# The meta tokens' share of the attention output: a matmul over 16 rows, or over 128 rows of which 112 are zeros

## The chip, the cores and the metric

The kernel runs on one core of one Trainium2 chip. The metric is the device time of one execution in microseconds (us). The five engines are named as in the profile: PE is TensorE, the matrix engine, with its weight loads listed apart as PEld; DVE is VectorE, ACT is ScalarE, POOL is GpSimd and SP is SyncE, which issues most of the DMAs.

## The reference, cut to what matters

One layer: 16 learned meta tokens are put ahead of 512 tokens of width 1024; one input projection feeds four heads of differential attention (values 128 wide) and eight heads of stick-breaking attention (values 64 wide); an output projection, a mixture of 16 experts and a norm follow. The part that the change touches is the weighted sum of the values, over all keys, the meta tokens' keys among them:

```python
h = jnp.concatenate([meta, x], axis=1)          # 16 + 512 rows
w = probs(qb1, k1) - lam * probs(qb2, k2)       # differential heads: weights over the keys
return jnp.einsum('bhqk,bhkd->bhqd', w, vf)
...
a = jnp.where(mask, jnp.exp(log_a), 0.0)        # stick-breaking heads
return jnp.einsum('bhqk,bhkd->bhqd', a, vf)
```

## The kernel before

Every engine has its own program, written out by hand; semaphores tie them together. The attention is cut into 48 units, a unit being one head and one block of 128 queries: units 0 to 31 are the eight stick-breaking heads (two heads take turns, block by block), units 32 to 47 the four differential heads. The list EVENTS, made by timeline(), sets the order on every engine. While a group of heads is worked on, PE also computes the input projection of the next group, in small pieces called steps; in the last group of heads it has the first part of the output projection instead. For unit u the list holds: score(u), half of the steps that belong there, turn(u-1), the other half, mix(u-1).

- score(u) multiplies queries and keys: L1690, over 64 rows (the width of a head). A stick-breaking head then adds a mask (L1695, 128 rows). Scores of two stick-breaking heads are made together, at the even unit; a differential unit makes its own. So behind mix(u-1) on PE stands a score when unit u+1 is even or differential, and a projection step otherwise.
- ACT, DVE and POOL make the weights of the unit from the scores.
- turn(u) transposes the weights, block of keys by block of keys, into PSUM (L1713), and the 16 meta columns last (L1715). ACT copies them into the tile `turned` (L978, and L980 for the meta rows), a part of attn_buf.
- mix(u) sums over the blocks of keys: t+1 matmuls over 128 rows for query block t (L1727), and one matmul for the meta tokens (L1728), which has 16 rows: `turned[0:META]` against `v_meta`. Its end releases ACT, which takes the result out of PSUM (L988 to L995). All operands here are float32, and the trace holds two records, a weight load and a matmul each, for every such matmul.

In L1580 to L1582 (mm3) stand the projections: three matmuls over 128 rows each. `v_meta` is written by ACT (L909), once for each of the four groups of heads; `v_meta` holds two groups in turn.

At its start POOL fills constants with memsets, iotas and selects; each counts up the semaphore consts, and CONSTS is the number of all of them. PE and DVE wait for it at unit 0, and POOL ahead of L697. In POOL's queue the constants stand behind ten small DMA issues and ahead of L685, where POOL makes the low half of the second piece of weights.

Of the kernel before, what the change touches and what calls it, by code (L numbers as in the profile page):

```python
# [6 lines left out]
ACT = mybir.ActivationFunctionType  # L7
# [6 lines left out]
P = 128  # L14
# [4 lines left out]
META = 16  # L19
# [15 lines left out]
LOGITS = GROUPS + EXPERTS  # L35
REL_LO = -(KEYS - 1)
REL_N = KEYS - 1 + P
CONSTS = 18
OVERFLOW = 7


# [71 lines left out]
def group_of(unit):  # L113
    sb, h, _ = unit
    return h // 4 if sb else 2 + h // 2
# [69 lines left out]
def hybrid_layer(nc, x, meta_tokens, rel_table, attn_norm, w_in, lambda_q1, lambda_k1, lambda_q2, lambda_k2,  # L185
# [17 lines left out]
    with ExitStack() as ctx:  # L203
        def sb(name, shape, dt=F32):
            return ctx.enter_context(nc.sbuf_tensor(name, shape, dt))

        def psum(name, shape):
            return ctx.enter_context(nc.psum_tensor(name, shape, F32))

        def sem(name):  # L210
            return ctx.enter_context(nc.semaphore(name))
# [13 lines left out]
        k_t = pool_buf[:, 4 * TOK:].rearrange("p (g b t) -> p g b t", g=2, b=2)  # L225
        v_buf = sb("v_buf", [P, 2 * TT * 256])
        v = v_buf[:, :].rearrange("p (g t n) -> p g t n", g=2, t=TT)
        v_meta = sb("v_meta", [META, 2, 256])

        attn_buf = sb("attn_buf", [P, 3 * PIECE])  # L230

# [8 lines left out]
        turned = attn_buf[:, behind:behind + 5 * P]  # L240
# [53 lines left out]
        PO = psum("PO", [P, 512])  # L294
# [60 lines left out]
        consts = sem("consts")  # L355
# [142 lines left out]
        def wait_used(eng, n):  # L498

            if n < IN_PIECES:  # L500
                outs_of = [o for o, (g, kind, _) in enumerate(OUTS) if 3 * g + PIECE_OF[kind] == n]
                eng.wait_ge(proj_ps, outs_of[-1] + 1)
            elif n < HEAD_PIECES:
                eng.wait_ge(wout_ps, TT * (n - IN_PIECES + 1))
            else:
                eng.wait_ge(piece_used, 2 * (n - HEAD_PIECES + 1))
# [128 lines left out]
        def _(pool):  # L635
# [26 lines left out]
            zero_rows = bias[:, :, :].rearrange("p a b -> p (a b)")[:, 0:D]  # L662
            pool.memset(zero_rows, 0.0).then_inc(consts, 1)
            pool.memset(chosen_x[:, TT, :], 0.0).then_inc(consts, 1)
            pool.wait_ge(consts, 7)
            pool.affine_select(out=ident_b[:, :], in_=ident_b[:, :], compare_op=ALU.not_equal, fill=1.0, base=0,
                               pattern=[[-1, P]], channel_multiplier=1).then_inc(consts, 1)

# [26 lines left out]

            pool.wait_ge(consts, CONSTS)
            pool.dma_start(token_of_slot.rearrange("(p c) o -> p (c o)", p=P), zero_i[:, :]).then_inc(st_zero, 16)  # L697
# [138 lines left out]
        def _(act):  # L836
# [56 lines left out]
            def empty(o):  # L893
                g, kind, i = OUTS[o]
                if kind not in ON_ACT:
                    return
                act.wait_ge(proj_ps, o + 1)

                if g >= 2:
                    act.wait_ge(mix_ps, UNITS_OF_GROUP[g - 1])  # L900
                bank = PJ[:, o % 2, :]
                if kind == "q":
                    scale = HD ** -0.5 if PROJ[g][0] else -(HD ** -0.5)
                    ins = act.activation(q_t[:, g % 2, i, :], bank, ACT.Copy, scale=scale)
                elif kind == "v":
                    ins = act.activation(v[:, g % 2, 2 * i:2 * i + 2, :], bank.rearrange("p (a n) -> p a n", a=2),
                                         ACT.Copy)
                else:
                    ins = act.activation(v_meta[:, g % 2, :], bank[0:META, 0:256], ACT.Copy)  # L909
                ins.then_inc(proj_act, 1)  # L910

            def mixed_copy(n):
# [9 lines left out]
            for ev in EVENTS:  # L922
                if ev[0] == "step":
                    _, o, s = ev
                    g, kind, i = OUTS[o]

                    if s in (0, 3) and o in BEGINS:
                        split_hi(BEGINS[o] + 1, (s // 3,))
                    if s == STEPS_OF[kind] - 1:
                        empty(o)  # L930
# [40 lines left out]
                elif ev[0] == "turn":  # L971
                    u = ev[1]
                    _, _, t = UNITS[u]
                    act.wait_ge(turned_ps, u + 1)
                    if u >= 1:

                        act.wait_ge(mix_ps, u)
                    act.activation(turned[:, 0:P * (t + 1)], TX[:, 0:P * (t + 1)], ACT.Copy).then_inc(turned_ok, 1)  # L978
                    src = TX[0:META, 384:512] if t < 3 else PO[0:META, 384:512]
                    act.activation(turned[0:META, 4 * P:5 * P], src, ACT.Copy).then_inc(turned_ok, 1)  # L980
                else:
                    u = ev[1]
                    sbk, head, t = UNITS[u]
                    act.wait_ge(mix_ps, u + 1)

                    if sbk:
                        at = TOK + HD * head
                        act.activation(junk[:, 0:HD], PO[:, 0:HD], ACT.Square,  # L988
                                       accum_out=head_ss[:, t, 4 + head:5 + head]).then_inc(head_sq, 1)
                        act.activation(rows[:, t, at:at + HD], PO[:, 0:HD], ACT.Copy).then_inc(mix_ok, 1)  # L990
                    else:
                        at = 2 * HD * head
                        act.activation(junk[:, :], PO[:, 0:2 * HD], ACT.Square, scale=row_inv[:, u % 2, 0:1],
                                       accum_out=head_ss[:, t, head:head + 1]).then_inc(head_sq, 1)
                        act.activation(rows[:, t, at:at + 2 * HD], PO[:, 0:2 * HD], ACT.Copy,  # L995
                                       scale=row_inv[:, u % 2, 0:1]).then_inc(mix_ok, 1)
# [148 lines left out]
        def _(dve):  # L1145
# [76 lines left out]
            def score(u):  # L1222
                sbk, head, t = UNITS[u]
                off = TOK - P * (t + 1)
                if sbk:
# [4 lines left out]
                    if u == 0:  # L1230
                        dve.wait_ge(consts, CONSTS)

# [342 lines left out]
        def _(pe):  # L1575
# [95 lines left out]
            def score(u):  # L1671
# [10 lines left out]
                if u == 0:  # L1682
                    pe.wait_ge(consts, CONSTS)
                seen = META + P * (t + 1)
# [32 lines left out]
            def mix(u):  # L1717
                sbk, head, t = UNITS[u]
                g = group_of(UNITS[u])
                width = HD if sbk else 2 * HD  # L1720
                c = slice(width * (head % 4), width * (head % 4) + width) if sbk else slice(
                    width * (head % 2), width * (head % 2) + width)
                pe.wait_ge(turned_ok, 2 * (u + 1))
                if u >= 1:
                    pe.wait_ge(mix_ok, u)
                for b in range(t + 1):
                    pe.matmul(PO[:, 0:width], turned[:, P * b:P * b + P], v[:, g % 2, b, c], start=(b == 0), stop=False)  # L1727
                pe.matmul(PO[:, 0:width], turned[0:META, 4 * P:5 * P], v_meta[:, g % 2, c], start=False,  # L1728
                          stop=True).then_inc(mix_ps, 1)

            def wait_bank(kind, n):
# [36 lines left out]
            for ev in EVENTS:  # L1768
                if ev[0] in ("norm_sb", "norm_df") or ev[0] == "step" and ev[1] < 2:
                    continue  # L1770
                {"step": step, "score": score, "turn": turn, "mix": mix, "mixed_turn": mixed_turn,
                 "wout": wout}[ev[0]](*ev[1:])
# [42 lines left out]
            for b in range(TT):  # L1815
                behind = PO[:, (b + 1) * EXPERTS:n_rank].rearrange("p (t n) -> p t n", n=EXPERTS)
                last = pe.matmul(behind, ones[:, :], chosen_x[:, b:b + 1, :].to_broadcast([P, TT - b, EXPERTS]),
                                 start=False, stop=(b == TT - 1))
            last.then_inc(rank_ps, 1)

            for c in range(2):
                pe.wait_ge(at_slot_ok, c + 3)
                for t in range(TT):
                    last = pe.matmul(TX[:, 0:2 * EXPERTS], at_slot[:, c, t, :], named[:, :, c, t, :],
                                     start=(c == 0 and t == 0), stop=(c == 1 and t == TT - 1))
# [171 lines left out]
```

## Time and profile before

| what | value |
|---|---|
| median of 3 runs | 674.44 us (674.24 to 674.73) |
| the profiled execution | 675.97 us, of which the traced span is 674.4 us |
| PE busy | 622.8 us, 92% of the span |
| DVE, ACT, POOL busy | 444.1 us, 420.2 us, 105.6 us |
| attention with the rest of the projection | about 65 to 305 us of the span |
| output projection, routing | about 305 to 360 us |
| experts | about 360 to 645 us |

The span begins with the program's first instruction and ends with its last. A matmul's end is modelled, so that the starts of matmuls and of weight loads, and the distances between them, say more than their durations. Weight loads overlap matmuls: the load for the next matmul runs while the one ahead of it is computed.

### The profile page before, as it was taken

The numbers are of one execution on the slowest core, as the hardware profiler recorded it, in microseconds if no ns is written. First come the engines' busy times: TensorE is split into PE (matmuls) and PEld (weight loads), VectorE is DVE, ScalarE is ACT, GpSimd is POOL, SyncE is SP. The second block draws the span as 40 slices with busy tenths as digits, with TensorE's granted clock in tenths as the row PEclk, the third lists the DMA queues.
The fourth block names the chain that finished last, engine by engine and source line by source line (L and its number), as shares of the span: only waits on it lengthen the run. The fifth ranks groups of instructions, "written<-read, shape, count | busy, mean of one in ns | idle before, by whom it ended". The sixth has DMA issues, their size and how long they took to land.

```text
span 674.4 us, 10411 instructions
## 1 busy us (share of the span) xinstructions
PE 622.8 (92%) x3509; PEld 519.2 (77%) x3509; DVE 444.1 (66%) x591; ACT 420.2 (62%) x790; POOL 105.6 (16%) x148
## 2 busy tenths in 40 slices
PE   2999999999999998988936999999999999999994
PEld 1898898889889976766835788888888888888761
DVE  3621343325324555564484899999999999999946
ACT  4613555555464556543533788888888888888735
POOL 7210332212110000000015011111001111110044
PEclk9999999999999999999966999999999999999998
DMA  9972542211011221008547899999999999999346
GB/s 239 338 225 81 183 156 85 80 63 50 15 63 63 80 79 63 1 0 308 192 163 184 280 381 401 399 399 398 399 397 399 398 399 399 399 400 402 121 145 262
DMA packets 67686, 153.28 MB, mean 227 GB/s; under 512 B 3628, under 2 KB 15948, under 8 KB 67648
## 3 DMA queue, kind: packets, MB, share of 16 engines
q1 hardware_dynamic: 58672, 122.23, 50.4%
q0 software_dynamic: 8976, 30.54, 12.3%
q8 instruction: 23, 0.38, 0.2%
q14 instruction: 15, 0.12, 0.1%
HBM read 136.48 MB, written 17.62 MB: 229 GB/s over the span
## 4 chain that ended last, share of the span: by engine, by line
PE 83%; DVE 6%; DMA 4%; ACT 4%; issue 2%; SPq 0%; POOLq 0%; DVEq 0%; POOL 0%; ACTq 0%
PE S L1580 12%; PE S L1582 12%; PE S L1581 12%; PE PJ L1580 10%; PE PJ L1581 9%; PE PJ L1582 9%; PE PO L1727 4%; PE S L1690 3%; PE PO L1728 3%; PE PJ L1834 2%; PE TX L1713 2%; DMA raw<-in_w_in_dram 2%; DVE w_lo L1158 1%; PE S L1962 1%; PE TX L1788 1%
## 5 line engine op out<-in xcount | busy, mean ns | idle before, releaser
L1580 PE MATMUL S<-w_hi,act_hi 128*128 128x512 f32 x384 | 153.6, 400 | 4.5 <-ACT act_hi L1031 2.1
L1582 PE MATMUL S<-w_hi,act_lo 128*128 128x512 f32 x384 | 150.7, 393 | 0.0
L1581 PE MATMUL S<-w_lo,act_hi 128*128 128x512 f32 x384 | 150.4, 392 | 0.0
L1486 DVE TENSOR_TENSOR w_lo<-raw,w_hi 128x1024 fp32r<-128x1024 f32 x90 | 108.7, 1222 | 7.3 <-ACT w_hi L1072 3.0
L1072 ACT ACTIVATE w_hi<-raw 128x1024 fp32r<-128x1024 f32 x90 | 95.4, 1060 | 19.0 <-PE S L1582 19.0
L1580 PEld LDWEIGHTS S<-w_hi,act_hi 128*128 128x128 f32 x384 | 72.8, 190 | 19.7 <-ACT act_hi L1031 2.4
L1582 PEld LDWEIGHTS S<-w_hi,act_lo 128*128 128x128 f32 x384 | 72.6, 189 | 15.5
L1581 PEld LDWEIGHTS S<-w_lo,act_hi 128*128 128x128 f32 x384 | 72.9, 190 | 14.2
L1580 PE MATMUL PJ<-w_hi,act_hi 128*128 128x256 f32 (+1 forms) x224 | 76.9, 343 | 6.6 <-DVE w_lo L1158 2.9
L1237 DVE TENSOR_TENSOR_SCAN attn_buf<-attn_buf 128x144 f32<-128x144 f32 (+3 forms) x32 | 27.4, 858 | 70.7 <-ACT attn_buf L962 70.7
L1581 PE MATMUL PJ<-w_lo,act_hi 128*128 128x256 f32 (+1 forms) x224 | 72.0, 321 | 0.0
L1582 PE MATMUL PJ<-w_hi,act_lo 128*128 128x256 f32 (+1 forms) x224 | 71.8, 321 | 0.0
L1158 DVE TENSOR_TENSOR w_lo<-raw,w_hi 128x1024 fp32r<-128x1024 f32 x38 | 49.9, 1328 | 27.2 <-ACT w_hi L858 27.1
L1580 PE MATMUL PJ<-act_hi,w_hi 128*128 128x264 f32 (+1 forms) x192 | 65.8, 343 | 0.0
L1582 PE MATMUL PJ<-act_hi,w_lo 128*128 128x264 f32 (+1 forms) x192 | 61.7, 321 | 0.0
L1581 PE MATMUL PJ<-act_lo,w_hi 128*128 128x264 f32 (+1 forms) x192 | 61.6, 321 | 0.0
L1580 PEld LDWEIGHTS PJ<-w_hi,act_hi 128*128 128x128 f32 x224 | 44.0, 197 | 14.3 <-issue 8.8
L1072 ACT ACTIVATE w_hi<-attn_buf 128x1024 fp32r<-128x1024 f32 x44 | 46.7, 1062 | 11.1 <-PE S L1582 11.1
L858 ACT ACTIVATE w_hi<-raw 128x1024 fp32r<-128x1024 f32 x40 | 41.3, 1054 | 17.6 <-PE PJ L1582 9.9
L1486 DVE TENSOR_TENSOR w_lo<-attn_buf,w_hi 128x1024 fp32r<-128x1024 f32 x44 | 51.1, 1216 | 0.0
L766 POOL DMA_DIRECT2D slot_rows<-rows x15 | 8.6, 572 | 244.1 <-DVE rows L1471 244.1
L1582 PEld LDWEIGHTS PJ<-w_hi,act_lo 128*128 128x128 f32 x224 | 44.1, 197 | 2.8
(235 smaller groups left out, 1077.2 us busy)
## 6 DMA issues: line engine op xcount, KB each, us to landing
raw<-in_w_down_dram SPq DMA_DIRECT2D x31, 1024.0 KB, 13.8
attn_buf<-in_w_gate_dram SPq DMA_DIRECT2D x16, 1024.0 KB, 13.8
raw<-in_w_in_dram SPq DMA_DIRECT2D x12, 1024.0 KB, 12.0
raw<-in_w_gate_dram SPq DMA_DIRECT2D x9, 1024.0 KB, 12.2
raw<-in_w_up_dram SPq DMA_DIRECT2D x9, 1024.0 KB, 12.0
attn_buf<-in_w_up_dram SPq DMA_DIRECT2D x8, 1024.0 KB, 13.5
v_buf<-in_w_up_dram SPq DMA_DIRECT2D x8, 1024.0 KB, 13.5
slot_rows<-rows POOLq DMA_DIRECT2D x15, 512.0 KB, 7.0
```

The costliest lines, as they stand in the source:

```text
L858: act.activation(w_hi[:, 2 * (n % 2) + half, :], raw_half(n, half), ACT.Copy).then_inc(piece_hi, 1)
L1072: act.activation(w_hi[:, 2 * (n % 2) + half, :], raw_half(m, half), ACT.Copy).then_inc(piece_hi, 1)
L1158: dve.tensor_tensor(w_lo[:, b, :], raw_half(n, half), w_hi[:, b, :].bitcast(F32), ALU.subtract).then_inc(piece_lo, 1)
L1237: dve.tensor_tensor_scan(stick[:, u % 2, off:KEYS][:, ::-1], keep, keep, 1.0, ALU.mult, ALU.bypass).then_inc(stick_ok, 1)
L1486: dve.tensor_tensor(w_lo[:, b, :], raw_half(m, half), w_hi[:, b, :].bitcast(F32), ALU.subtract).then_inc(piece_lo, 1)
L1580: pe.matmul(dst, lh, rh, start=start, stop=False)
L1581: pe.matmul(dst, lh, rl, start=False, stop=False)
L1582: return pe.matmul(dst, ll, rh, start=False, stop=stop)
L1690: last = pe.matmul(score_tile(n + m, t)[:, c], q_t[r:r + HD, g % 2, b, P * t:P * t + P], k_t[r:r + HD, g % 2, b, c], start=True, stop=not ...
L1713: pe.transpose(TX[:, P * b:P * b + P], w[:, META + P * b:META + P * b + P], ident[:, :])
L1727: pe.matmul(PO[:, 0:width], turned[:, P * b:P * b + P], v[:, g % 2, b, c], start=(b == 0), stop=False)
L1728: pe.matmul(PO[:, 0:width], turned[0:META, 4 * P:5 * P], v_meta[:, g % 2, c], start=False, stop=True).then_inc(mix_ps, 1)
```

## The change

The meta rows' matmul takes all 128 rows of `turned` and of `v_meta`. For that `v_meta` has 128 partitions in place of 16, and POOL sets both tiles to zero once, ahead of its other constants; the 16 rows in use are written as before. CONSTS grows from 18 to 20, and ACT waits for it before it writes `v_meta` for the first time.

```diff
-CONSTS = 18
+CONSTS = 20
...
-        v_meta = sb("v_meta", [META, 2, 256])
+        v_meta = sb("v_meta", [P, 2, 256])
...
+            pool.memset(turned[:, 4 * P:5 * P], 0.0).then_inc(consts, 1)
+            pool.memset(v_meta[:, :, :], 0.0).then_inc(consts, 1)
-            pool.wait_ge(consts, 7)
+            pool.wait_ge(consts, 9)
...
-                    ins = act.activation(v_meta[:, g % 2, :], bank[0:META, 0:256], ACT.Copy)
+                    if g == 0:
+                        act.wait_ge(consts, CONSTS)
+                    ins = act.activation(v_meta[0:META, g % 2, :], bank[0:META, 0:256], ACT.Copy)
...
-                pe.matmul(PO[:, 0:width], turned[0:META, 4 * P:5 * P], v_meta[:, g % 2, c], start=False,
+                pe.matmul(PO[:, 0:width], turned[:, 4 * P:5 * P], v_meta[:, g % 2, c], start=False,
                           stop=True).then_inc(mix_ps, 1)
```

No instruction of PE, ACT, DVE or SP changes its place. On POOL two memsets are put in among the constants. Its program there, before:

```order
26 L663 MEMSET attn_buf 128x1024
27 L664 MEMSET chosen_x 128x16
28 L666 AFFINE_SELECT ident_b<-ident_b 128x128
29 L669 AFFINE_SELECT future_b<-future_b 128x128
30 L672 AFFINE_SELECT before<-before 128x128
```

And with the change (lines are numbered two to four higher from here on):

```order
26 L663 MEMSET attn_buf 128x1024
27 L664 MEMSET chosen_x 128x16
28 L665 MEMSET attn_buf 128x128
29 L666 MEMSET v_meta 128x512
30 L668 AFFINE_SELECT ident_b<-ident_b 128x128
31 L671 AFFINE_SELECT future_b<-future_b 128x128
32 L674 AFFINE_SELECT before<-before 128x128
```

Everything behind the two memsets on POOL moves two places back; nothing else moves.

## Rows read from the trace of the kernel before

**Rows 1.** The page: the span, and TensorE's busy time, share and instructions.

```profile
span 674.4 us, 10411 instructions
PE 622.8 (92%) x3509; PEld 519.2 (77%) x3509; DVE 444.1 (66%) x591; ACT 420.2 (62%) x790; POOL 105.6 (16%) x148
```

**Rows 2.** Busy time by stretch, with granted clock and DMA share.

```profile
core 0: us, PE busy (x) PEld busy (x) DVE busy (x) ACT busy (x) POOL busy (x), PEclk, DMA share, GB/s
65.00:245.00 180.00, 179.29 (x1295) 156.94 (x1294) 71.11 (x113) 95.99 (x314) 32.36 (x47) 1.00 0.23 79
245.00:305.00 60.00, 55.49 (x305) 42.20 (x304) 33.04 (x86) 32.52 (x104) 0.68 (x2) 1.00 0.11 40
343.00:367.00 24.00, 8.72 (x35) 6.86 (x36) 15.01 (x57) 4.14 (x7) 7.76 (x8) 0.51 0.40 127
```

**Rows 3.** All of L1727 and L1728: durations ns (min/median/max), starts, forms.

```profile
L1727 PE MATMUL PO<-v_buf,attn_buf x240: 217/275/378, 69.5 to 304.0; 128*128 128x64 f32 x80, 128*128 128x128 f32 x40
L1728 PE MATMUL PO<-v_meta,attn_buf x96: 270/294/373, 69.8 to 304.4; 16*128 16x64 f32 x64, 16*128 16x128 f32 x32
```

**Rows 4.** Weight loads in order of time (start, us): a mix, then a score.

```profile
119.74 0.64 PEld L1727 LDWEIGHTS PO<-v_buf,attn_buf 128*128 128x128 f32 x5
120.45 0.29 PEld L1728 LDWEIGHTS PO<-v_meta,attn_buf 16*128 16x128 f32 x2
120.81 0.75 PEld L1690 LDWEIGHTS S<-pool_buf 64*128 64x128 f32 x8
```

**Rows 5.** Weight loads in order of time: a mix, then a projection step.

```profile
124.80 0.74 PEld L1727 LDWEIGHTS PO<-v_buf,attn_buf 128*128 128x128 f32 x6 [0.47 <-ACT attn_buf L980]
125.61 0.29 PEld L1728 LDWEIGHTS PO<-v_meta,attn_buf 16*128 16x128 f32 x2
125.98 0.19 PEld L1580 LDWEIGHTS PJ<-act_hi,w_hi 128*128 128x128 f32 x1
```

**Rows 6.** Matmuls in order of time, the same place.

```profile
125.62 0.43 PE L1728 MATMUL PO<-v_meta,attn_buf 16*128 16x64 f32 x2
125.98 0.50 PE L1580 MATMUL PJ<-act_hi,w_hi 128*128 128x512 f32 x1
126.32 0.40 PE L1581 MATMUL PJ<-act_lo,w_hi 128*128 128x512 f32 x1
126.55 0.39 PE L1582 MATMUL PJ<-act_hi,w_lo 128*128 128x512 f32 x1
```

**Rows 7.** Weight loads in order of time: a mix of a differential head, then a score.

```profile
211.41 0.31 PEld L1727 LDWEIGHTS PO<-v_buf,attn_buf 128*128 128x128 f32 x2
211.84 0.29 PEld L1728 LDWEIGHTS PO<-v_meta,attn_buf 16*128 16x128 f32 x2
212.25 0.30 PEld L1690 LDWEIGHTS S<-pool_buf 64*128 64x128 f32 x4
```

**Rows 8.** Weight loads: from a projection step into a mix.

```profile
81.59 0.19 PEld L1581 LDWEIGHTS PJ<-w_lo,act_hi 128*128 128x128 f32 x1
81.71 0.19 PEld L1582 LDWEIGHTS PJ<-w_hi,act_lo 128*128 128x128 f32 x1
81.83 0.54 PEld L1727 LDWEIGHTS PO<-v_buf,attn_buf 128*128 128x128 f32 x4
```

**Rows 9.** Weight loads: from 128 rows to 32 rows, early in the program.

```profile
36.21 0.19 PEld L1582 LDWEIGHTS PJ<-w_hi,act_lo 128*128 128x128 f32 x1
36.54 0.09 PEld L1656 LDWEIGHTS TX<-attn_buf,rel_sb 32*4 32x4 f32 x2
```

**Rows 10.** The chain that ended last, in order of time, 281.8 to 291 us.

```profile
281.85 0.41 PE PO L1728 x2
282.26 0.71 PE S L1690 x4
...
289.48 0.68 DVE rows L1310
290.16 0.48 DVE attn_buf L1246
```

**Rows 11.** POOL in order of time, around its constants.

```profile
10.30 1.03 POOL L663 MEMSET attn_buf<- 128x1024 f32 x1
...
13.29 0.25 POOL L680 IOTA over_ids<- 128x112 f32 x1
24.84 2.40 POOL L685 TENSOR_TENSOR w_lo<-raw,w_hi 128x1024 fp32r<-128x1024 f32 x1 [11.30 <-ACT w_hi L858]
```

**Rows 12.** ACT in order of time: the first copy into v_meta.

```profile
40.87 0.37 ACT L909 ACTIVATE v_meta<-PJ 16x256 f32<-16x256 f32 x1 [3.63 <-PE PJ L1582]
```

## The prediction

> **What bounds the kernel now.** The page comes first: PE is busy for 92% of a span of 674.4 us, the other engines for two thirds at most [rows 1]. A share over the whole program says nothing of one stage, so the second view is the table of stretches. From 65 to 245 us PE is busy for 179.29 of 180 us at the full granted clock; from 245 to 305 us for 55.49 of 60 us [rows 2]. These two stretches hold all of L1727 and L1728 [rows 3], so nearly all that PE saves there should come off the end: what follows (output projection, routing, experts) starts when PE has got through it.
>
> "Busy" hides what matters here, since a modelled matmul lasts about 0.28 us and overlaps the next. So the third view is PE's weight loads one by one, by their starts. Inside a mix they follow each other at (0.64 - 0.19) / 4 = 0.11 us [rows 4] or (0.74 - 0.19) / 5 = 0.11 us [rows 5]: each load runs under the matmuls ahead of it. From a projection step into a mix, 128 rows to 128 rows, the distance is 0.12 us, as between two loads of the step (81.59, 81.71, 81.83) [rows 8]: another kind of matmul costs nothing. But into L1728, with 16 rows, and out of it there are holes: the load waits until the matmul ahead is nearly through. The same happens where a 32-row matmul follows a 128-row one (36.21 to 36.54, 0.33 us where 0.12 is usual) [rows 9]. So it is the change in the number of rows that costs, not the line.
>
> **The change, part by part.** L1728 keeps its columns, its two records per unit and its place; with 128 rows its loads are like those of L1727, 0.19 us long against 0.18, at a distance of 0.11 us that both forms show [rows 4, 5]. Its extra rows add nothing that I can see: a matmul's time goes by its columns, 64 or 128 here as before [rows 3]. What goes away are the holes, and they differ by what stands behind the mix. By the order of the events, 15 stick-breaking units have a projection step behind them, 17 a score; of the 16 differential units 14 have a score behind them and the last two transposes, whose holes I leave out, since other engines end the wait there.
>
> *Stick-breaking, a step behind (15).* The first L1728 load was due at 124.80 + 6 x 0.11 = 125.46 and came at 125.61 [rows 5]: 0.15 us. Without holes the first load of L1580 would come two places later, at 125.68, and came at 125.98. There is a second part: the matmuls L1580 and L1581 stand 0.34 us apart, L1581 and L1582 0.23 us [rows 6], because the first has to wait for its own load. Undisturbed, a matmul starts some 0.06 to 0.12 us behind its load (half a distance, or a whole one), so L1580 at 125.74 to 125.80 and L1581 0.23 us later, at 125.97 to 126.03, in place of 126.32. That is 0.29 to 0.35 us; I take 0.33, nearer to the short matmuls ahead of it. 15 x 0.33 = 4.95 us.
>
> *Stick-breaking, a score behind (17).* The score has 64 rows. The hole out of L1728 (second load about 120.56, next 120.81) [rows 4] stays, since 128 to 64 is a change as well. No row of this trace shows 128 to 64 without a wait on something else; the bounds are the 0.25 us from 16 to 64 rows and the 0.33 us from 128 to 32 [rows 4, 9], which both come to a load about 0.2 us behind the start of the last matmul (a 256-wide matmul there, a 64-wide one here). I take no difference. Left is the hole into L1728: due at 119.74 + 5 x 0.11 = 120.30, came at 120.45 [rows 4], 0.15 us, of which some 0.01 goes in the rhythm of the pair: 0.14. 17 x 0.14 = 2.4 us.
>
> *Differential (16).* Matmuls are 128 wide and the hole is deeper: due at 211.41 + 2 x 0.12 = 211.65, came at 211.84 [rows 7], 0.19 us. Two of the 16 mixes are not on the chain that sets the end: from the score at 282.26 it goes through DVE and ACT to 290.16 and passes by the mix between [rows 10], and likewise about 264 us. 14 x 0.19 = 2.65 us.
>
> *What is added.* Two memsets on POOL: one of 128x1024 took 1.03 us [rows 11], so half and an eighth of that, together about 0.65 us (2.1 us if size were no matter). POOL's constants end at 13.54 us, and its next work starts at 24.84 us, after 11.30 us of waiting for ACT [rows 11]: that wait hides it. Without this cover it would be 0.65 us late into L685, with its successor's low half of the weights. ACT's new wait stands ahead of its copy at 40.87 us [rows 12], when the constants have been done for some 26 us; queued behind it would be ACT's next split of weights, and PE waits for that. Both cost nothing.
>
> *Sum:* 4.95 + 2.4 + 2.65 = 10.0 us. The profiled execution took 675.97 us, so the like of it 666.0; the median of the runs is 1.5 us below that one, so 674.44 - 10.0 = **664.4 us**. All behind 305 us starts earlier by the same amount, the loads of expert weights too, as they are released by PE's and DVE's progress.
>
> **The rivals.**
>
> *The holes stay.* If what holds a load back were that it addresses rows which a matmul in flight uses, 128 rows after 128 would have to wait as well, and the change would be worth nothing: 674.4 us. Against it stand the distances of 0.11 us inside L1727 and 0.12 us into it [rows 4, 8]. The Trainium skill has this rule (TensorE: Matmul & The Clock Gate, What overlaps and what doesn't): a weight load overlaps matmuls in flight only when its row group differs. By that rule the sum would be nil and by the rows it is 10.0 us; the trace disagrees with it for equal rows. Chance 0.03.
>
> *128 to 64 rows costs more than 16 to 64.* The slower end: 31 scores stand behind a mix, so an extra 10.0 / 31 = 0.32 us at each would eat all, and 0.4 us would give 676.8. It would be more than any change of rows in the trace costs. Chance 0.02; half of it, 0.1 us at each, gives 667.5.
>
> *The saving is partly absorbed.* From 245 us on PE waits for 4.5 of 60 us [rows 2], and DVE and ACT lie close behind it. If the eleven mixes there (the units from 37 on) give nothing, 9 of the 14 counted go: 10.0 - 1.7 = 8.3, 666.1 us; with 0.29 for the step units and 0.12 for the score units as well, 4.35 + 2.05 + 5 x 0.19 = 7.35, 667.1 us. Should waits for ACT eat half of all, 669.4 us. Chance 0.12 for less than 7 us.
>
> *The clock's return moves.* From 343 to 367 us the mean granted clock is 0.51, the level of 1.2 GHz: PE is busy for 8.72 of 24 us there, waiting for routing [rows 2]. It may come back to 2.4 GHz sooner or later with respect to PE's work; at full speed that work would take about half of its 8.72 us, so no more than some 4 us hang on it, and I give it 1 us to both sides.
>
> **How the numbers follow.** The forecast with its bounds has 0.80: from 7.1 us gained (absorption as above, with some of the clock) to 11.9 us (0.35, 0.15 and 0.20 us in all 48 units, 11.0, and 0.9 from the clock): 662.5 to 667.3 us. Outside it, 0.12 for less than that but still faster, 0.03 for more, 0.03 for nothing and 0.02 for slower. A measurement of this kernel tells 0.2%, 1.35 us, from no change. Faster 0.95, same 0.03, slower 0.02.
>
> **What the profile of the changed kernel would show.** The loads of the meta line have 128 rows and follow the last load of the line ahead (L1727 before) at 0.11 us; behind them a step's load follows at 0.11 to 0.12 us, and its first two matmuls stand 0.23 us (512 wide) or 0.12 us (256 wide) apart. A score's load still comes about 0.2 us behind the start of the last meta matmul. The stretch from 65 us to the last mix, 240 us now, is 9 to 10 us shorter, and the experts take what they took. The prediction is wrong if the 0.15 us hole into the meta line is still there, if the load of a score comes later than 0.25 us behind its matmul, or if waits of PE for ACT and DVE grow by what the holes gave back.

## The result and the profile after

The changed kernel takes 668.58 us (median of 6 executions, 666.81 to 670.73), the kernel before 674.59 us beside it (6 executions, 673.98 to 675.87): a ratio of 0.9911, 95% interval 0.9885 to 0.9937. It is faster by 6.0 us where 10.0 were forecast, and lies 1.3 us above the top of the range. The holes went nearly as forecast; the total did not follow.

The page of the changed kernel, the lines that answer to [rows 1] (its lines are numbered four higher from mm3 on, so L1732 is the meta line and L1731 the line ahead of it):

```profile
span 666.1 us, 10414 instructions
PE 614.2 (92%) x3509; PEld 514.8 (77%) x3509; DVE 444.4 (67%) x591; ACT 420.1 (63%) x790; POOL 106.3 (16%) x150
```

Weight loads of the changed kernel, a mix with a score behind it, the place of [rows 4]:

```profile
115.02 0.86 PEld L1731 LDWEIGHTS PO<-v_buf,attn_buf 128*128 128x128 f32 x6
115.81 0.30 PEld L1732 LDWEIGHTS PO<-v_meta,attn_buf 128*128 128x128 f32 x2
116.18 0.52 PEld L1694 LDWEIGHTS S<-pool_buf 64*128 64x128 f32 x6
```

The last load of L1731 starts at 115.02 + 0.86 - 0.19 = 115.69, the first of the meta line 0.12 us later: the hole into it is gone. The second meta load is at 115.92 and the score's at 116.18, 0.26 us behind it: the hole before the score is still there, as deep as the 0.25 us of before. 128 to 64 rows costs what 16 to 64 did.

The same of a mix with a projection step behind it, loads first and matmuls second, the place of [rows 5, 6]:

```profile
120.17 0.74 PEld L1731 LDWEIGHTS PO<-v_buf,attn_buf 128*128 128x128 f32 x6 [0.47 <-ACT attn_buf L984]
120.84 0.30 PEld L1732 LDWEIGHTS PO<-v_meta,attn_buf 128*128 128x128 f32 x2
121.06 0.19 PEld L1584 LDWEIGHTS PJ<-act_hi,w_hi 128*128 128x128 f32 x1
```

```profile
120.89 0.39 PE L1732 MATMUL PO<-v_meta,attn_buf 128*128 128x64 f32 x2
121.09 0.47 PE L1584 MATMUL PJ<-act_hi,w_hi 128*128 128x512 f32 x1
121.40 0.39 PE L1585 MATMUL PJ<-act_lo,w_hi 128*128 128x512 f32 x1
```

Both holes are gone (0.12 and 0.11 us). But the first two matmuls of the step stand 0.31 us apart, not 0.23. The kernel before showed this already, behind another short matmul of 128 rows (L1695, the score's mask), where no hole is:

```profile
122.00 0.48 PE L1580 MATMUL PJ<-act_hi,w_hi 128*128 128x512 f32 x1
122.31 0.40 PE L1581 MATMUL PJ<-act_lo,w_hi 128*128 128x512 f32 x1
```

A differential unit in the changed kernel, the place of [rows 7]:

```profile
203.00 0.31 PEld L1731 LDWEIGHTS PO<-v_buf,attn_buf 128*128 128x128 f32 x2
203.23 0.30 PEld L1732 LDWEIGHTS PO<-v_meta,attn_buf 128*128 128x128 f32 x2
203.66 0.30 PEld L1694 LDWEIGHTS S<-pool_buf 64*128 64x128 f32 x4
```

0.23 us for two loads, no hole. To sum up, I set each matmul of the one trace against the same matmul of the other and read how far it moved from just before a mix to behind it. Mixes are numbered like the units, from 0. The 17 stick-breaking mixes ahead of a score moved what follows by 0.131 to 0.140 us, the 15 ahead of a step by 0.273 to 0.291 us, the differential ones by 0.185 to 0.191 us, but for the very last, mix 47, with 0.34 us. Two of these gains, 0.18 and 0.16 us, were lost again behind mixes 40 and 44, the two that the chain passes by. From the first mix to mix 46 PE gains 8.8 us, with mix 47 9.1 us.

POOL in the changed kernel, around its constants, the place of [rows 11]:

```profile
11.27 0.29 POOL L665 MEMSET attn_buf<- 128x128 f32 x1
11.42 0.61 POOL L666 MEMSET v_meta<- 128x512 f32 x1
...
13.61 0.25 POOL L682 IOTA over_ids<- 128x112 f32 x1
24.26 4.75 POOL L687 TENSOR_TENSOR w_lo<-raw,w_hi 128x1024 fp32r<-128x1024 f32 x2 [10.41 <-ACT w_hi L860]
```

The constants end 0.32 us later, and the wait behind them is still over 10 us: the memsets cost nothing.

So where did the rest go? Not into PE's waits. These are PE's waits from 230 to 331 us, in the kernel before and then in the changed one (in total, times, longest):

```profile
PE PO L1727 <- ACT attn_buf L980: 2.7, 4, 1.1
PE PJ L1580 <- DVE act_lo L1268: 1.8, 1, 1.8
PE PJ L1580 <- DVE h L1281: 1.4, 2, 0.9
PE TX L1713 <- ACT rows L995: 0.9, 1, 0.9
```

```profile
PE PO L1731 <- ACT attn_buf L984: 2.8, 4, 1.1
PE PJ L1584 <- DVE act_lo L1272: 1.9, 1, 1.9
PE PJ L1584 <- DVE h L1285: 1.6, 2, 1.1
PE TX L1717 <- ACT rows L999: 0.9, 1, 0.9
```

6.8 us against 7.2. What differs is the clock. The end of the attention and what follows in the changed kernel, busy time by stretch; ahead of the last two columns stands PEclk, the share of full speed that TensorE was granted (1.00 is 2.4 GHz, 0.50 is 1.2 GHz):

```profile
290.00:297.00 7.00, 3.59 (x26) 3.04 (x27) 2.71 (x4) 3.92 (x14) 0.00 (x0) 1.00 0.21 59
297.00:301.00 4.00, 4.00 (x13) 3.09 (x12) 0.00 (x0) 0.00 (x0) 0.00 (x0) 0.57 1.01 382
301.00:331.00 30.00, 29.56 (x174) 25.13 (x172) 16.56 (x19) 17.18 (x32) 1.68 (x4) 1.00 0.66 246
331.00:358.00 27.00, 10.97 (x49) 9.12 (x49) 16.61 (x60) 4.64 (x7) 7.73 (x8) 0.51 0.46 151
```

The like of its first two in the kernel before:

```profile
301.00:308.00 7.00, 3.85 (x25) 3.08 (x26) 2.71 (x4) 3.81 (x14) 0.00 (x0) 1.00 0.17 61
308.00:312.00 4.00, 3.56 (x18) 2.75 (x17) 1.00 (x2) 0.69 (x1) 0.00 (x0) 1.00 0.97 361
```

In both kernels PE is busy for about half of the 7 us in which the last units end; behind them the changed kernel runs at 0.57 of the clock for 4 us (13 matmuls in place of 18), the kernel before at 1.00. By the matmul-to-matmul comparison that costs 1.55 us. The long stretch at half clock in the routing begins at about 331 us of 666 in place of 343 of 674 [rows 2], with PE 9.5 us ahead by then about 2 us sooner in the work, which costs 1.14 us more. The trace of before, in its turn, has a short stretch of 0.57 at 32 to 36 us that the trace of the change has not; it costs 1.5 us, as much as the profiled execution of before was above its median. The pair of traces, 675.97 and 667.67 us, thus differs by 8.3 us; the clock moves a pair of executions by 1 to 3 us either way.

Two traces are few, but the mean granted clock of every execution is on record. In all twelve executions of the changed kernel (the six here and the six of again, below) it was 0.968 to 0.974, in the median 0.972. In the 54 executions of the kernel before beside the experiments it was 0.969 to 0.977, in the median 0.976; only 17 of them lie at 0.974 or below, and they took 677.7 us in the median where the other 37 took 675.4 us. With the two levels this gives, as an estimate, 37 us at half clock in an execution of the changed kernel and 32 us in one of the kernel before; 5 us more at half clock take back 2.5 us at most. So the loss to the clock is no matter of the one trace.

### The profile page after: what moved, and what is told of

It is laid out like the page before. It is cut to its first block, busy times and chain, and to the rows that moved or that the text cites. A ratio compares the mean times of both kernels' runs of the same rounds, so it can differ in the third digit from the quotient of the medians.

```text
span 666.1 us, 10414 instructions
## 1 busy us (share of the span) xinstructions
PE 614.2 (92%) x3509; PEld 514.8 (77%) x3509; DVE 444.4 (67%) x591; ACT 420.1 (63%) x790; POOL 106.3 (16%) x150
## 4 chain that ended last, share of the span: by engine, by line
PE 84%; DVE 5%; DMA 4%; ACT 3%; issue 2%; SPq 0%; POOLq 0%; DVEq 0%; POOL 0%; ACTq 0%
PE S L1584 13%; PE S L1586 12%; PE S L1585 12%; PE PJ L1584 10%; PE PJ L1585 9%; PE PJ L1586 9%; PE PO L1731 4%; PE S L1694 4%; PE PJ L1838 2%; PE TX L1717 2%; DMA raw<-in_w_in_dram 2%; PE PO L1732 2%; PE TX L1792 1%; PE S L1966 1%; DMA pool_buf<-normed_rows,tile_tokens 1%
```

## The experiments

Theory A: the holes at a change of rows are the whole direct gain, 9 us. Theory B: waits for other engines absorb part of it. Theory C: stretches at half clock take part of it back. Each diff is against the changed kernel unless the text says otherwise. Ratios are to the kernel before on the same chip (676.04, 675.79 and 675.48 us in the three sets, medians of 20, 17 and 17 executions; the first set is again to rows64, the third is warm_diff2, warm_start and before_start). By the 95% intervals each ratio is known to 0.0017 to 0.0027, 1.1 to 1.8 us.

**The changed kernel again** (again), no edit.

> The changed kernel once more, to see where its executions differ. Theory A (the holes at a change of rows go, and stretches at the half clock, which lie differently from execution to execution, give part of it back): from the first mix to the last PE is 9.0 us earlier than in the kernel before, as in the first trace of the change (15 x 0.28, 17 x 0.137, 14 x 0.19), whatever the whole time is; the whole time differs by 1.5 us or so for each half-clock stretch of some 3.4 us that falls into busy work, so 666 to 671 us. Theory B (the saving is absorbed by waits for ACT and DVE): the 9.0 us are smaller in an execution that is slower, and PE's waits for ACT and DVE between 240 and 305 us are longer.

668.38 us (666.83 to 670.59), ratio 0.9891 (0.9867 to 0.9916), now 7.7 us below the kernel before. From the first mix to mix 46 PE gained 8.8 us, as in the first trace, and the clock was at half near 32 us as well as for a few us from 294 us:

```profile
294.00:298.00 4.00, 3.87 (x18) 3.46 (x18) 0.53 (x1) 1.74 (x7) 0.00 (x0) 0.57 0.00 0
```

This second stretch cost 0.9 us, and the fall in the routing 1.5 us more than in the kernel before. PE's waits for ACT and DVE between 240 and 306 us add up to 6.4 us, less than the 7.2 us of the first trace. Theory B falls. From the first comparison to this one the changed kernel's median moved by 0.2 us and that of the kernel before by 1.5 us, so the 6.0 us were partly a matter of which executions of the kernel before were drawn.

**128 rows for the stick-breaking units only** (stick_only), **and for the differential ones only** (diff_only, the other way round).

```diff
-                pe.matmul(PO[:, 0:width], turned[:, 4 * P:5 * P], v_meta[:, g % 2, c], start=False,
+                m_rows = P if sbk else META
+                pe.matmul(PO[:, 0:width], turned[0:m_rows, 4 * P:5 * P], v_meta[0:m_rows, g % 2, c], start=False,
```

> 128 rows for the 32 stick-breaking units, 16 rows still for the 16 differential ones. Theory A: 15 x 0.28 + 17 x 0.137 = 6.5 us earlier at the end of the stick-breaking units, nothing more up to 305 us, where the differential holes of 0.19 us stay; the whole time about 668.1 us if the clock's half-speed stretches lie as in the kernel before, which is no worse than the full change. Theory B: the same 6.5 us up to 205 us, since PE waits for nobody there, but less of it left at 305 us.

> 128 rows for the 16 differential units alone. Theory A: 14 x 0.19 = 2.7 us earlier at 305 us, nothing before 205 us; whole time 671.9 us, or 1 to 3 us more if the clock now falls to half near the end of the attention as it did in the first trace of the change. Theory B: under 1 us.

stick_only: 668.94 us (666.33 to 675.55), ratio 0.9877 (0.9854 to 0.9901): 7.1 us below the kernel before, and not to be told from the full change. In its trace PE gained 6.35 us over the stick-breaking mixes, and 0.00 at each differential one. That traced execution was the longest, 675.55 us, with all of the gain lost: its clock fell three times ahead of the routing, near 32 us as in the trace of the kernel before, and in these stretches:

```profile
260.00:264.00 4.00, 3.77 (x11) 2.96 (x12) 2.75 (x9) 1.87 (x6) 0.00 (x0) 0.58 0.71 259
...
298.00:309.00 11.00, 9.85 (x32) 7.92 (x33) 2.10 (x3) 2.61 (x9) 0.00 (x0) 0.53 0.53 194
```

The first took back 1.6 us and the second 3.3 us, without one differential hole changed; the routing took the rest. Its other six executions have a mean granted clock of 0.974 to 0.979, above that of the full change: what the full change gains more at the differential units probably goes back by the clock. diff_only: 674.47 us, ratio 0.9985 (0.9966 to 1.0004). In its trace PE gained 2.4 us at 300 us, as theory A has it, and the clock was at half for a few us from 304 us; 1.6 us of the median is left, as the second half of the expectation has it, but within its uncertainty of nothing.

**The meta matmul over 64 rows** (rows64): m_rows is HD, 64, in every unit.

> The meta matmul over 64 rows, the number that a score has. Theory A: what costs is that the number of rows changes. Then the hole into the meta line stays (0.15 to 0.2 us), the hole before a score goes (17 x 0.137 + 14 x 0.19 = 5.0 us), the hole before a projection step stays: 669.6 us. Rival: any matmul of fewer than 128 rows has holes on both sides, or the holes come from 16 being less than a quarter of the array: then 674.6 us, or all 9 us.

672.51 us, ratio 0.9950 (0.9930 to 0.9970). Its weight loads, a mix ahead of a score and one ahead of a step:

```profile
118.91 0.87 PEld L1731 LDWEIGHTS PO<-v_buf,attn_buf 128*128 128x128 f32 x6
119.85 0.18 PEld L1733 LDWEIGHTS PO<-v_meta,attn_buf 64*128 64x128 f32 x1
119.87 0.18 PEld L1694 LDWEIGHTS S<-pool_buf 64*128 64x128 f32 x1
119.96 0.19 PEld L1733 LDWEIGHTS PO<-v_meta,attn_buf 64*128 64x128 f32 x1
```

```profile
124.06 0.74 PEld L1731 LDWEIGHTS PO<-v_buf,attn_buf 128*128 128x128 f32 x6 [0.47 <-ACT attn_buf L984]
124.88 0.29 PEld L1733 LDWEIGHTS PO<-v_meta,attn_buf 64*128 64x128 f32 x2
125.24 0.19 PEld L1584 LDWEIGHTS PJ<-act_hi,w_hi 128*128 128x128 f32 x1
```

From 64 rows to 64 there is no hole; the first of the score's loads even starts between the two meta loads. From 64 to 128 the hole stays (second meta load at 124.99, the step's at 125.24, 0.25 us). Mix by mix, PE gained 0.142 to 0.147 us where a score stands behind a stick-breaking mix, 0.19 to 0.20 us where one stands behind a differential mix, and nothing (0.01 us either way) where a step does. From the first mix to mix 46 that is 4.7 us, 5.0 expected. So what costs is that the number of rows changes, among the 16, 32, 64 and 128 seen here, not that 16 is few; the rivals fall. The median gained 3.5 us only, and in the trace the clock was at half again, from 299 us.

**Fillers near the end of the attention** (warm_diff), and once more (warm_diff2). PE multiplies constants into PSUM that nobody reads, ahead of waits. The count is 16, 6 and 12 ahead of the mixes 39, 40 and 47, 12 ahead of the last turn and 26 ahead of the first output projection behind it.

```diff
+            def keep(n, dst):
+                for _ in range(n):
+                    pe.matmul(dst, ident_b[:, :], before[:, :], start=True, stop=True)
...
+                keep({39: 16, 40: 6, 47: 12}.get(u, 0), S[:, 0, 0:P])
                 pe.wait_ge(turned_ok, 2 * (u + 1))
```

> The changed kernel, with 72 short matmuls on constants (128x128, results read by nobody) put ahead of five waits of PE near the end of the attention, none longer than the wait it stands ahead of. Theory C (what the change gained is partly given back by the clock, which falls to half for some 3.4 us near 295 to 304 us because PE waits there for ACT and DVE): that half-clock stretch is gone from the trace, and the time is 1 to 2 us below the changed kernel, 666.5 to 667.5 us. Rival (the stretch near 300 us has nothing to do with these waits, or the fillers delay the work behind them): the stretch stays, and the time is that of the changed kernel or up to 1 us more.

> warm_diff once more beside the other two, on the same chip: theory C 666 us again, 2 us or so below the changed kernel; the rival (a good chip or a lucky sample) 668.4 us.

666.05 us (663.93 to 666.77), ratio 0.9850 (0.9830 to 0.9871), and 665.96 us the second time, 0.9846 (0.9819 to 0.9873): 2.4 us below the changed kernel, a little more than expected. The trace, in the stretches shown of the changed kernel above:

```profile
290.00:297.00 7.00, 6.15 (x73) 5.58 (x71) 2.71 (x4) 4.00 (x14) 0.00 (x0) 1.00 0.21 48
297.00:301.00 4.00, 3.56 (x18) 2.75 (x17) 0.98 (x2) 0.69 (x1) 0.00 (x0) 1.00 1.04 399
...
331.00:355.00 24.00, 7.97 (x35) 6.21 (x35) 14.89 (x59) 3.85 (x6) 6.83 (x7) 0.50 0.45 149
```

PE is kept busy for 6.15 of 7 us, the clock stays at 1.00, and the 4 us behind hold 18 matmuls again. This settles the fall near 300 us: it goes with PE's waits there. All six traces with the change or a part of it and without these fillers have a stretch at half clock that begins between 294 and 304 us (the first trace of the change, again, stick_only, diff_only, rows64, warm_route below); none of the four with them has one there (warm_diff, warm_diff2, warm_both, warm_start). The gain has a second part that was not expected: the long half-clock stretch lasts 24 us here, as in the kernel before, and 27 us in both traces of the changed kernel. Set against the kernel before, up to the clock's return PE loses 1.2 and 1.4 us over the routing in those two and nothing in warm_diff and warm_diff2.

**Fillers in the routing** (warm_route), 36, 12 and 70 ahead of its three long waits, **and both sets** (warm_both).

> The changed kernel, with 118 such short matmuls ahead of three waits of PE in the routing (4.1, 1.4 and 8.1 us long). Theory C: the long half-clock stretch, 332 to 359 us, becomes shorter or breaks up, and up to half of PE's busy time in it comes back: 1 to 4 us, 664.5 to 667.5 us. Rival: the gate does not count these matmuls or comes back no sooner: same time as the changed kernel, 668.4 us.

> Both sets of fillers in the changed kernel. Theory C: the two gains add up, 663.5 to 666.5 us, and the executions lie closer together than those of the changed kernel. Rival: 668.4 us with the same spread.

warm_route: 668.26 us, ratio 0.9894 (0.9875 to 0.9913), the time of the changed kernel. The clock did answer:

```profile
333.00:340.00 7.00, 6.72 (x62) 6.45 (x61) 4.77 (x21) 0.00 (x0) 0.00 (x0) 0.53 0.28 112
340.00:350.00 10.00, 4.62 (x82) 4.18 (x78) 7.48 (x31) 1.71 (x3) 2.19 (x2) 0.99 0.53 197
350.00:360.00 10.00, 7.81 (x22) 6.19 (x23) 3.61 (x9) 2.49 (x4) 5.59 (x6) 0.50 0.46 105
```

It came back in the middle, where PE waits for routing and the gather, and was at half again for the experts' first matmuls. Time won by the clock where PE waits is worth nothing: a miss. warm_both took 666.43 us (664.91 to 667.42), ratio 0.9858 (0.9839 to 0.9877), no better than warm_diff alone.

**The kernel before, with both sets of fillers** (before_warm).

> Both sets of fillers in the kernel before, with the meta matmul over 16 rows. Theory A with C: with the clock held in both, the holes alone are left between this kernel and warm_both, 9.0 us (8.5 to 9.5) between their medians, more than the 6 to 7.7 us between the kernel before and the changed one. Rival B (the holes' saving is absorbed elsewhere): the difference stays at 6 to 7.5 us.

675.30 us (673.40 to 677.33), ratio 0.9993 (0.9977 to 1.0010): 8.9 us above warm_both.

**Fillers near 17 to 33 us as well** (warm_start, on top of warm_diff; 30, 14 and 8 ahead of three waits, and a wait for POOL's constants ahead of the first of them), **and the same in the kernel before** (before_start).

> The changed kernel with the fillers near the end of the attention, as in warm_diff, and 52 more ahead of PE's waits between 17 and 33 us. Theory C: the half-clock stretch of 3.4 us near 32 us, which is in some traces of every kernel and costs 1.5 us, does not occur; the executions lie closer together and the median is 1 to 2 us below that of warm_diff, 664 to 665 us. Rival (that stretch does not depend on these waits): same median and spread as warm_diff, 666 us.

> The kernel before with the same fillers as warm_start. Theory A with C: 9.0 us (8.5 to 9.5) above warm_start, about 673.5 us. Rival B: 6 to 7.5 us above it.

warm_start: 664.28 us (662.83 to 665.82), ratio 0.9823 (0.9797 to 0.9848), the fastest version tried. The early stretch at half clock, first in the kernel before, second the stretch in warm_start:

```profile
32.00:36.00 4.00, 3.98 (x21) 4.00 (x22) 0.65 (x7) 0.20 (x1) 0.00 (x0) 0.57 1.10 348
```

```profile
17.00:34.00 17.00, 16.61 (x147) 15.22 (x145) 10.29 (x16) 10.58 (x23) 4.74 (x2) 1.00 1.10 339
34.00:64.00 30.00, 29.31 (x198) 26.42 (x197) 7.79 (x12) 7.81 (x12) 3.29 (x7) 1.00 0.55 170
```

One trace without it proves little, as the first trace of the change, diff_only, warm_diff and before_warm lack it too, with no filler there. The median, 1.7 us below warm_diff2 on the same chip, speaks for it, but the two intervals overlap, and the mean granted clock is 0.976 in the median of both: that the early stretch was worth these 1.7 us is not shown. The executions did not draw together. before_start: 673.48 us (671.43 to 675.60), ratio 0.9965 (0.9948 to 0.9982), 9.2 us above warm_start. Its trace still has a fall, near 264 us, where no filler stands. With the clock propped in both kernels, the change is worth 8.9 and 9.2 us in medians, what the holes sum up to in the traces (9.1 us). With 1.1 to 1.8 us on each ratio, neither figure alone is told from the 7.7 us of again; the 6.0 us of the first comparison is further off.

## Why the prediction was wrong, point by point

- That PE bounds the program up to 305 us, and that a change of rows makes the next load wait: right. rows64 shows it from the other side. The rival by which the holes stay falls: loads of 128 rows follow each other at 0.11 to 0.12 us.
- The score units at 0.14 and the differential ones at 0.19 us: measured 0.137 and 0.19. That 128 to 64 rows costs no more than 16 to 64, and that two differential gains fall by the wayside: right.
- The number of differential units that count, 14: right by luck. I left out the last two, and two more as off the chain; that leaves 12, and 12 x 0.19 = 2.3 us, where I summed up 14. The two off the chain were lost, but the last two, mixes 46 and 47, gave 0.19 and 0.34 us. In all PE gained 2.8 us at the differential units, near the 2.65 of the sum.
- The step units at 0.33 us: wrong, 0.28, below the lower end that I gave. I expected the first two matmuls of a step 0.23 us apart and they stand 0.31 apart; the kernel before had shown that behind L1695. 15 x 0.05 = 0.75 us of the miss.
- The memsets and ACT's wait at nothing: right.
- "The saving is partly absorbed" by waits for ACT and DVE: the waits grew by 0.4 us only. So of the 10.0 us summed up, 9.1 us came off PE's way to the end of the attention.
- **The step that failed is the clock**: "I give it 1 us to both sides", and in the routing alone. I took the granted clock of 1.00 from 65 to 305 us in one trace for a property of the kernel. The changed kernel fell to 1.2 GHz near 300 us in both of its traces, where the prediction has no term: 1.55 us in the first, 0.9 us in the second. In the routing, where it has 1 us, the fall came sooner: 1.14 and 1.5 us. The 9.1 us less the 2.7 us of the first trace are 6.4, near the 6.0 of the first comparison; a second set gave 7.7. Over all executions the mean granted clock is 0.972 with the change and 0.976 without. The rest of the spread probably lies in how these stretches fall from one execution to the next, in the kernel before too.

What stays open: why the clock fell behind the last units in every trace with the change and not in the one trace of before, though PE's waits there are nearly the same. Fillers show that the waits matter; the traces do not show what tipped it. By its mean clocks the kernel before may fall there too in some of its executions, which no trace shows.

## What to carry to other kernels

In these traces a matmul with another number of rows than its neighbours makes the next weight load wait, once going in (0.14 to 0.19 us) and once coming out (another 0.14 us ahead of a step); filling it up with rows of zeros cost nothing here, with the memsets hidden in a wait of POOL, and took away the holes wherever the neighbour had that number too. Price such a hole by the same kind of neighbour without one, down to the second matmul behind it. And a saving on an engine that waits a little ahead of busy work can be handed back by its clock, here 2.7 of 9.1 us in the first trace: look at the waits that lead into busy stretches, and at more than one trace, before the range is drawn.

## What the hardware showed that was not expected

A 64-row load of the score starts 0.02 us behind the first 64-row load of the meta line, and ahead of its second (119.85, 119.87, 119.96 in rows64): no hole between lines of equal row number. The two loads probably fill different halves of the array, since the score works on rows 0 to 63 and 64 to 127 in turn and the meta line on rows 0 to 63; the trace does not name the rows. And PE's clock answered to matmuls on constants whose results nobody reads: 47 more matmuls in the 7 us around 290 to 297 us, where PE otherwise waits for half of the time, kept it at 1.00; all 72 fillers together were worth 2.4 us in the median, without a change to the work itself.
